# Two more cache buffers for the sample, and a new order around the first conv tiles of an eight-core decoder trunk

## The chip, the cores and the metric

One Trainium2 chip, all 8 cores. Each core runs the same program on its own prompt and its own 16 samples; nothing passes between cores. The metric is the device time in microseconds of the slowest core, as the median of several runs.

## What is computed

Two layers of a decoder trunk, for a prompt group and a sample group that share the weights. Layer 0, cut to what matters here:

```python
p  = rmsnorm(x) @ w_in_even                      # z_a, its gate, z_b
za = p[:, :D_A] * sigmoid(p[:, D_A:2*D_A])
ya = silu(layernorm(causal_dwconv(za, w=31)))    # mixer A
yb = einsum(multiscale_pool(zb), pool_b_w)       # mixer B, windows 2, 4, 8, 16
x  = x + concat(ya, yb) @ w_out_even
x  = x + cross_attn(rmsnorm(x), mem_k, mem_v, wq, wo)   # 4 heads, 256 memory tokens
x  = x + swiglu(rmsnorm(x))
```

Layer 1 has another mixer and the same attention and SwiGLU; a last RMSNorm follows. The prompt has 2048 tokens on each core. Each sample is one token with a cache of its own: keys and values of 256 tokens by 1024, in both layers.

## The kernel before

The prompt's 2048 tokens are four tiles of 512 (t = 0 to 3), held channel-first in `xT[t]`. The 16 sample tokens ride beside them in narrow tiles (`S` in keys). Every engine has its own hand-written program; helpers called in the same order on each engine (`pe_in`, `act_in`, `dve_in`, ...) make one stage. Waits are on counting semaphores, and PSUM's 8 banks are handed out in turn: a group of matmuls that gets a bank waits until the work that last used it has read it. One bank is held for the sample's `evs` from the end of the third tile's projection to the output projection of tile 1.

**The start of layer 0.** Tile 0 is loaded in four quarters by SyncE (line 435). GpSimd issues the casting loads of the input weights `Win` (lines 523, 525) and behind them the first half of tile 1's `x` (line 526). Its second half goes through SyncE's queue (line 441), as two quarters. PE forms the mean square of tile 0, then projects it in four column groups c (a, g, z: three matmul groups each; lines 888 and 711). For each c ScalarE takes the sigmoid of g (line 1487) and copies z (line 1494), VectorE makes `za` (line 1998) and the pooled sums (lines 2040 to 2054). The conv of 31 taps is four shifted copies of `za` across partitions: 8 small DMAs for every two channel groups (a half) on SyncE's queue (shifts 0 and 1) and 8 on GpSimd's (shifts 2 and 3), all at line 504 (`put_z4`), then 32 by 4 matmuls for each c (line 915). Each channel group of a conv is read out three times by ScalarE (lines 1520 to 1522). The squares of tile 1, four quarters by ScalarE (line 1394), are taken inside `act_in(0)`: quarters 0 and 1 after z of c = 2, quarter 2 after the sigmoid of c = 3, quarter 3 after z of c = 3. PE sums them (line 805) after the conv of c = 0, 1, and ahead of the last pool matmul (line 924). ScalarE makes the reciprocal root (lines 1427, 1429), VectorE the normed tile (line 1930), and PE's next projection starts with its first eighth (line 888). The tap matrices `CW` are built by VectorE at line 1832 from `w4`, which ScalarE's queue loads ahead of the table `prm` (lines 1299, 1300).

**From tile 2 to tile 3.** After the projection of tile 2, PE does the output projection of tile 1 (8 groups, `pe_out`), the sample's layernorm sums (`pe_ln(S)`), the mean square of tile 3 (`pe_rms`), the pool and conv of tile 2, and the projection of tile 3. VectorE adds tile 1's output to `x` (line 1973) in between the pools g = 1, 2, 3 of tile 2 (two, two and four adds, called from `dve_in`), and only then makes the sample's conv sum (lines 2098 to 2105). ScalarE waits for that sum, makes two small tiles of it (lines 1552, 1553), and then squares tile 3 (line 1413).

**The sample's cache.** In each layer GpSimd streams 4 pieces of `wq_x` (q), 2 pieces of `wo_x` for the prompt (o), 16 key tiles (k), 16 value tiles (v) and 4 pieces of `wo_x` (w) through nine buffers of 512 KB each, in the order written in `CACHE_BUF`, all issued at line 629. A load waits for the reader of what its buffer held before. The loads of the first SwiGLU units (`pool_gu`, line 678) and of `w_down` sit in the same queue between them. PE reads them in steps put between the prompt's attention work: q at line 711, k at line 1082, v at line 1104. The buffers 7 and 8 lie where the second SwiGLU unit's weights go, so `pool_gu(1)` waits for their last values. `KT` and `VT` are the prompt's keys and values; `KT` is last read when the four heads are folded into `G` (`pe_fold_g`), `VT` when they are folded into `VW` (`pe_fold_v`).

Of the kernel before, what the change touches and what calls it, by code (L numbers as in the profile page):

```python
# [16 lines left out]
NS = 16  # L17
# [26 lines left out]
def fold_heads(b):  # L44
# [31 lines left out]
def g_len(g):  # L76
# [134 lines left out]
def build_program():  # L211
# [16 lines left out]
    bs_c = din("bs_c", [1, 4, 128]); w_out_odd = din("w_out_odd", [1, D, D])  # L228
# [10 lines left out]
    with ExitStack() as es:  # L239
        T = Table()  # L240
# [116 lines left out]
        KTs = [[av(r, o, [128, 8, 256], BF16) for r, o in CB[l]] for l in range(2)]  # L357
        Pm = av(W, 38976, [128, 2, 4, 256], BF16)
# [71 lines left out]
        def sp_prog(p):  # L430
# [34 lines left out]
            e.dma_start(out=bsF, in_=bs_c[0].rearrange("h i -> (h i)").partition_broadcast(128)).then_inc(*T.land("d_bs", 0))  # L465
# [40 lines left out]
        def pool_prog(p):  # L506
# [19 lines left out]
            e.dma_start(out=xT[1][:, 0:4, :], in_=x_t[1, :, 0:4, :]).then_inc(*T.land("d_xt1", 0))  # L526
# [6 lines left out]
            for half in range(2):  # L533
                put_z4(p, 0, half, (2, 3), "d_zp%d")
            p.wait_ge("d_z41", (0, 1, 3))
# [76 lines left out]
        def pool_cache(p, l, kind, n):  # L612
            r = cache_buf(kind, n)
            before = cache_before(kind, n)
            if before is not None:
                p.wait_ge(*cache_read(l, *before))
            elif r in (3, 4) and l == 0:
                p.wait_ge("a_lny", (3, 3))
            elif r >= 3:
                p.wait_ge("m_out", ("m%d" % l, 3, 7))  # L620
            if kind == "q":
                dst, src = KTs[l][r], wq_x[l].rearrange("(k p) f -> p k f", p=128)[:, :, n * 256:(n + 1) * 256]
            elif kind == "k":
                dst, src = KTs[l][r], ckt[l, n]
            elif kind == "v":
                dst, src = KV[l][r], cv[l, n]
            else:
                dst, src = KV[l][r], wo_x[l, n * 256:(n + 1) * 256, :].rearrange("(k p) f -> p k f", p=128)
            p.e.dma_start(out=dst, in_=src).then_inc(*T.land("d_kv%d" % r, (kind, l, n)))

        def pool_attn(p, l):
# [24 lines left out]
            for n in range(7):  # L656
                pool_cache(p, l, "v", n)
            pool_gu(p, l, 0)
            for n in range(7, 13):
                pool_cache(p, l, "v", n)  # L660
            pool_gu(p, l, 1)
            for n in range(13, NS):
                pool_cache(p, l, "v", n)
# [4 lines left out]
        def pool_gu(p, l, u):  # L668
            g, f, n = UNITS[u]
            if u == 0:  # L670
                p.wait_ge("m_s", (l, 3, 3, 1))
            if u == 1:
                p.wait_ge("m_so", (l, 6))
            if u >= 2:
                p.wait_ge("m_u", (l, u - 2, S))
            for j, w in enumerate((w_gate, w_up)):
                src = w[l].rearrange("(k p) f -> p k f", p=128)
                p.e.dma_start(out=gu[u % 2][j][:, :, 0:n * 128], in_=src[:, :, f * 128:(f + n) * 128]).then_inc(*T.land("d_gu%d" % (u % 2), (l, u, j)))  # L678
# [10 lines left out]
        def pool_ffn(p, l):  # L689
            for u in range(2, len(UNITS)):  # L690
                if l == 0 and u == LAST:
                    p.wait_ge("d_wsf", 0)
# [21 lines left out]
        def pe_prog(p):  # L714
# [6 lines left out]
            pe_conv(p, 0, (0, 1))  # L721
            pe_rms_parts(p, 1)
            pe_pool(p, 0, (3,))
# [572 lines left out]
        def act_prog(p):  # L1296
            e = p.e
            p.norm = p.norm_s = None
            e.dma_start(out=w4, in_=w4_in[:, :]).then_inc(*T.land("d_w4", 0))
# [10 lines left out]
            act_conv(p, 0, (0, 1))  # L1310
            act_rstd(p, "mix0", 1)
            act_pooly(p, 0, (3,))
# [168 lines left out]
        def act_in(p, t, sample=None):  # L1481
            e = p.e
            for c in range(4):
# [4 lines left out]
                if t == 0 and c == 3:  # L1488
                    act_sq_part(p, 1, 2)
# [12 lines left out]
                if t == 0 and c >= 2:  # L1502
                    for s in ((0, 1), (3,))[c - 2]:
                        act_sq_part(p, 1, s)
# [315 lines left out]
        def dve_prog(p):  # L1820
# [10 lines left out]
            p.wait_ge("d_w4", 0)  # L1831
# [18 lines left out]
            for t in (1, 2):  # L1850
                if t == 1:
                    dve_out(p, "m0", 0)
# [26 lines left out]
            p.wait_ge("d_bs", 0)  # L1879
# [103 lines left out]
        def dve_in(p, t):  # L1983
# [30 lines left out]
            for g in (range(1, 4) if t else (3,)):  # L2014
                dve_pool(p, t, g)
                if t >= 2:
                    dve_out(p, "m0", t - 1, ((0, 2), (2, 4), (4, 8))[g - 1])
# [535 lines left out]
```

## Time and profile before

| | us |
|---|---|
| median of 3 runs (slowest core) | 1762.93 (1762.84 to 1763.31) |
| the profiled execution, its own time | 1765.31 |
| its span on the slowest core, core 6 | 1763.8 |
| spans of the other cores | 1751.0 to 1762.0 |
| TensorE (PE) busy on core 6 | 1707.4 (97% of the span) |
| VectorE, ScalarE, GpSimd busy | 843.6, 557.5, 165.2 |

The span runs from the first to the last instruction. PE's busy time counts matmuls also at half clock, so what PE loses stands in two places: its idle time (56 us), and the stretches where the granted clock is below 1.00. The profile names for each idle stretch of an engine what ended it. DMA queues are software ones (GpSimd, q0) and hardware ones (SyncE and ScalarE, q1 and q10).

### The profile page before, as it was taken

The page shows a single profiled execution, that of the slowest core. Times are in us where ns is not written, and L with a number is a line of the kernel's source. Part 1 is how long each engine was busy: PE and PEld are TensorE (multiplying, and loading weights), DVE is VectorE, ACT ScalarE, POOL GpSimd, SP SyncE. Part 2 cuts the span into 40 slices and gives each one's busy share as a digit, 9 for nine tenths or more (in the row PEclk, how much of TensorE's full clock was granted, in tenths as well). Part 3 has the DMA queues.
Part 4 walks back from the last instruction along what each step waited for, and adds up shares of the span by engine and source line. Part 5 has one row for each costly group of instructions (what it writes and reads, how often), then busy time and mean ns, then how long its engine had stood idle before and what let it go on. Part 6 is the DMA issues. An engine that isn't in the chain of part 4 may idle for free.

```text
span 1763.8 us, 28937 instructions; the slowest of 8 cores (1751.0 to 1763.8 us)
## 1 busy us (share of the span) xinstructions
PE 1707.4 (97%) x10964; PEld 826.5 (47%) x10964; DVE 843.6 (48%) x1480; ACT 557.5 (32%) x971; POOL 165.2 (9%) x263
## 2 busy tenths in 40 slices
PE   6898999999999999999999999999999999999997
PEld 2454454444445455444444445444444444444444
DVE  4555666564432422332487775656445224134246
ACT  3764766544111011011212214555431110110144
POOL 2322212011101000000100000110100000000000
PEclk9999999999999999999999999999999999999998
DMA  9984478868464614420630003695947122231013
GB/s 186 207 157 111 110 110 123 139 111 132 62 95 75 105 19 78 72 37 1 108 49 3 1 1 55 90 172 99 146 82 108 27 32 51 37 42 31 1 50 143
DMA packets 108805, 143.59 MB, mean 81 GB/s; under 512 B 7248, under 2 KB 78544, under 8 KB 107232
## 3 DMA queue, kind: packets, MB, share of 16 engines
q0 software_dynamic: 93552, 116.76, 42.1%
q1 hardware_dynamic: 13152, 22.45, 4.2%
q10 hardware_dynamic: 1968, 2.54, 0.4%
q8 instruction: 91, 1.49, 0.4%
q14 instruction: 42, 0.34, 0.1%
HBM read 226.84 MB, written 14.58 MB: 137 GB/s over the span
## 4 chain that ended last, share of the span: by engine, by line
PE 86%; DMA 7%; ACT 3%; DVE 2%; issue 1%; POOL 1%; SPq 0%; DVEq 0%; ACTq 0%; POOLq 0%
PE pb L711 84%; DMA xT<-x_t 2%; DMA W<-cv 2%; DMA xT<-wk_x 1%; DMA W<-wq_x 1%; PE pb L995 1%; ACT hA L1413 1%; DMA xT<-wv_x 1%; PE pb L1082 0%; DVE xT L1973 0%; PE pb L1104 0%; ACT W L1522 0%; SPq L504 0%; DMA W<-W 0%; PE pb L1292 0%
## 5 line engine op out<-in xcount | busy, mean ns | idle before, releaser
L711 PE MATMUL pb<-hA,slots 128*128 128x512 bf16 x3920 | 857.2, 379 | 1.4 <-DVE hA L1930 0.7
L711 PEld LDWEIGHTS pb<-hA,slots 128*128 128x128 bf16 x3920 | 380.9, 98 | 456.7 <-issue 6.0
L711 PE MATMUL pb<-W,slots 128*128 128x512 bf16 (+2 forms) x1760 | 364.7, 367 | 0.4 <-DVE W L2261 0.4
L2261 DVE TENSOR_TENSOR W<-W,pb 128x512 bf16<-128x512 f32 x168 | 115.5, 688 | 456.9 <-PE pb L711 428.3
L1688 ACT ACTIVATE W<-pb 128x512 f32<-128x512 f32 x168 | 100.2, 597 | 649.6 <-PE pb L711 649.5
L711 PEld LDWEIGHTS pb<-W,slots 128*128 128x128 bf16 x1760 | 166.8, 98 | 186.2 <-issue 0.6
L2282 DVE TENSOR_TENSOR xT<-xT,pb 128x512 f32<-128x512 f32 x248 | 169.1, 686 | 109.4 <-PE pb L711 109.4
L711 PE MATMUL pb<-slots,hA 128*128 128x512 bf16 x640 | 145.8, 382 | 0.6 <-ACT sm L1435 0.3
L1930 DVE SCALAR_TENSOR_TENSOR hA<-xT,prm,W 128x512 bf16<-128x512 f32 x128 | 87.7, 746 | 45.1 <-ACT W L1429 45.1
L1973 DVE TENSOR_TENSOR xT<-xT,pb 128x512 f32<-128x512 f32 x128 | 83.6, 682 | 44.8 <-PE pb L711 44.5
L711 PEld LDWEIGHTS pb<-slots,hA 128*128 128x128 bf16 x640 | 61.0, 98 | 74.4 <-issue 7.2
L1413 ACT ACTIVATE hA<-xT 128x4096 bf16<-128x4096 f32 x22 | 79.5, 3621 | 17.5 <-DVE xT L2282 11.0
L2139 DVE TENSOR_REDUCE sm<-pb 128x2 f32<-128x512 f32 x64 | 43.1, 684 | 44.6 <-PE pb L711 44.5
L711 PE MATMUL pb<-slots 128*128 128x512 bf16 x256 | 58.9, 387 | 0.0
L711 PE MATMUL pb<-W,hA 128*128 128x512 bf16 x256 | 56.0, 379 | 0.0
L678 POOL DMA_DIRECT2D slots<-w_gate x16 | 14.2, 888 | 357.3 <-PE pb L711 356.8
L711 PE MATMUL pb<-hA,ones_rms 128*128 128x512 bf16 (+2 forms) x160 | 36.9, 376 | 5.7 <-ACT hA L1413 4.2
L2154 DVE TENSOR_SCALAR W<-W,sm 128x256 bf16<-128x256 f32 x128 | 38.1, 360 | 6.1 <-DVE sm L2149 5.7
L504 POOL DMA_DIRECT2D W<-W x64 | 34.2, 542 | 57.9 <-DVE W L1998 57.8
L711 PEld LDWEIGHTS pb<-W,hA 128*128 128x128 bf16 x256 | 25.0, 98 | 30.4 <-issue 0.4
L711 PEld LDWEIGHTS pb<-slots 128*128 128x128 bf16 x256 | 24.7, 99 | 29.5 <-issue 3.0
L1585 ACT ACTIVATE W<-pb,sm 128x256 f32<-128x256 f32 x64 | 35.3, 568 | 5.5 <-DVE sm L2144 5.5
(279 smaller groups left out, 1245.8 us busy)
## 6 DMA issues: line engine op xcount, KB each, us to landing
W<-cv POOLq DMA_DIRECT2D x24, 512.0 KB, 10.5
slots<-w_gate POOLq DMA_DIRECT2D x12, 768.0 KB, 10.1
slots<-w_up POOLq DMA_DIRECT2D x12, 768.0 KB, 13.8
slots<-w_down POOLq DMA_DIRECT2D x6, 1536.0 KB, 22.2
y_t<-xT SPq DMA_DIRECT2D x7, 1024.0 KB, 3.9
W<-ckt POOLq DMA_DIRECT2D x12, 512.0 KB, 17.2
hA<-ckt POOLq DMA_DIRECT2D x12, 512.0 KB, 22.1
xT<-x_t POOLq DMA_DIRECT2D x5, 1024.0 KB, 17.4
```

Of the source, the lines that this page charges most:

```text
L504: p.e.dma_start(out=Z4[32 * s:32 * s + 32, c0:c0 + 2, j, 0:n], in_=za[32 * j:32 * j + 32, c0:c0 + 2, s:s + n]).then_inc(*T.land(kind % hal ...
L711: inst = p.e.matmul(out, lhsT=l, rhs=r, start=start and i == 0, stop=stop and i == n - 1)
L995: i = e.transpose(out=bf(b)[:, j * 128:(j + 1) * 128], in_=Pn[l][s % 2][:, h, mc * 128:(mc + 1) * 128], identity=ident_b[:])
L1413: i = p.e.activation(out=hbuf(n, t)[:, ks, :], in_=xT[t][:, ks, :], func=AF.Square)
L1585: e.activation(out=Pun[r][:, h, :], in_=bk(("s", l, t, s, h // 2))[:, (h % 2) * 256:(h % 2) * 256 + 256], func=AF.Exp, bias=sm2[r][:, h:h ...
L1688: p.e.activation(out=silu_buf(p, l), in_=bk(("g", l, f, t))[:, :], func=AF.Silu).then_inc(*T.tick("a_silu", (l, f, t), frees=("g", l, f, t)))
L1930: i = p.e.scalar_tensor_tensor(out=hbuf(n, t)[:, k, :], in0=xT[t][:, k, :], scalar=prm[:, g0 + k:g0 + k + 1], in1=rstd_of(n, t), op0=ALU.m ...
L1973: p.e.tensor_tensor(out=xT[t][:, oc, :], in0=xT[t][:, oc, :], in1=bk(("out", n, t, oc))[:, :], op=ALU.add).then_inc(*T.tick("v_add", (n, t ...
L2139: inst = e.tensor_reduce(out=sm2[r][:, 2 * i:2 * i + 2], in_=bk(("s", l, t, s, i))[:, :].rearrange("p (h m) -> p h m", m=256), axis=AX.X, ...
L2154: inst = e.tensor_scalar(out=Pn[l][r][:, h, :], in0=Pun[r][:, h, :], scalar1=sm2[r][:, 8 + h:9 + h], scalar2=None, op0=ALU.mult)
L2261: p.e.tensor_tensor(out=act[:, f - g_first(g), t, :], in0=silu_buf(p, l), in1=bk(("u", l, f, t))[:, :], op=ALU.mult).then_inc(*T.tick("v_a ...
L2282: p.e.tensor_tensor(out=xT[t][:, oc, :], in0=xT[t][:, oc, :], in1=bk(("d", l, g, t, oc))[:, :], op=ALU.add).then_inc(*T.tick("v_add", ("d" ...
```

## The change

- `CACHE_BUF` has 11 buffers. Buffer 9 is `KT` and buffer 10 is `VT`, taken once the prompt's last fold has read them; q3 is in buffer 9, and k, v and w go round more buffers. Nine values are issued ahead of `pool_gu(0)` instead of seven, three ahead of `pool_gu(1)`, which now waits for value 8 instead of 6.
- GpSimd issues its half of tile 1's `x` behind the first eight copies of `za`, not ahead of the constants.
- ScalarE squares tile 1 after the read-out of the first two conv groups, quarters 2, 3, 0, 1; PE does the last pool matmul ahead of the mean square, and ScalarE its read-out ahead of the reciprocal root.
- VectorE adds tile 1's output in one piece, after the pools of tile 2 and the sample's conv sum, ahead of the sample's variance. For the last round (t = 3) the adds stay between the pools.
- The semaphores `d_w4` and `d_bs` are merged into `d_prm` and `d_wsf`, so VectorE builds `CW` only once `prm` has landed too.

```diff
 CACHE_BUF = {
-    ("o", 0): 8, ("o", 1): 7, ("q", 0): 0, ("q", 1): 1, ("q", 2): 2, ("o", 2): 3, ("o", 3): 4, ("q", 3): 0,
-    ("k", 0): 1, ("k", 1): 2, ("k", 2): 5, ("k", 3): 6, ("k", 4): 0, ("k", 5): 7, ("k", 6): 8, ("k", 7): 3,
-    ("k", 8): 4, ("k", 9): 1, ("k", 10): 2, ("k", 11): 5, ("k", 12): 6, ("k", 13): 0, ("k", 14): 7, ("k", 15): 8,
-    ("v", 0): 5, ("v", 1): 6, ("v", 2): 1, ("v", 3): 2, ("v", 4): 0, ("v", 5): 7, ("v", 6): 8, ("v", 7): 1,
-    ("v", 8): 2, ("v", 9): 0, ("v", 10): 1, ("v", 11): 2, ("v", 12): 0, ("v", 13): 1, ("v", 14): 2, ("v", 15): 0,
-    ("w", 0): 1, ("w", 1): 2, ("w", 2): 0, ("w", 3): 1,
+    ("o", 0): 8, ("o", 1): 7, ("q", 0): 0, ("q", 1): 1, ("q", 2): 2, ("o", 2): 3, ("o", 3): 4, ("q", 3): 9,
+    ("k", 0): 5, ("k", 1): 6, ("k", 2): 0, ("k", 3): 1, ("k", 4): 2, ("k", 5): 8, ("k", 6): 7, ("k", 7): 3,
+    ("k", 8): 4, ("k", 9): 9, ("k", 10): 10, ("k", 11): 0, ("k", 12): 1, ("k", 13): 2, ("k", 14): 8, ("k", 15): 7,
+    ("v", 0): 5, ("v", 1): 6, ("v", 2): 9, ("v", 3): 10, ("v", 4): 0, ("v", 5): 1, ("v", 6): 2, ("v", 7): 8,
+    ("v", 8): 7, ("v", 9): 9, ("v", 10): 10, ("v", 11): 0, ("v", 12): 1, ("v", 13): 2, ("v", 14): 9, ("v", 15): 10,
+    ("w", 0): 0, ("w", 1): 1, ("w", 2): 2, ("w", 3): 9,
 }
...
+        for l in range(2):
+            for done in (KT, VT):
+                KTs[l].append(done[:, :, :])
+                KV[l].append(done[:, :, :].rearrange("p (c a) b -> p c (a b)", c=2))
...
 # pool_prog
-            e.dma_start(out=xT[1][:, 0:4, :], in_=x_t[1, :, 0:4, :]).then_inc(*T.land("d_xt1", 0))
...
             for half in range(2):
                 put_z4(p, 0, half, (2, 3), "d_zp%d")
+                if half == 0:
+                    e.dma_start(out=xT[1][:, 0:4, :], in_=x_t[1, :, 0:4, :]).then_inc(*T.land("d_xt1", 0))
...
 # pool_cache
+            elif r == 9:
+                p.wait_ge("m_gf", (l, 3, 3))
+            elif r == 10:
+                p.wait_ge("m_vw", (l, 3, 3))
...
 # pool_attn
-            for n in range(7):
+            for n in range(9):
                 pool_cache(p, l, "v", n)
             pool_gu(p, l, 0)
-            for n in range(7, 13):
+            for n in range(9, 12):
                 pool_cache(p, l, "v", n)
             pool_gu(p, l, 1)
-            for n in range(13, NS):
+            for n in range(12, NS):
                 pool_cache(p, l, "v", n)
...
 # pool_gu
             if u == 1:
-                p.wait_ge("m_so", (l, 6))
+                p.wait_ge("m_so", (l, 8))
...
 # pe_prog
             pe_conv(p, 0, (0, 1))
+            pe_pool(p, 0, (3,))
             pe_rms_parts(p, 1)
-            pe_pool(p, 0, (3,))
             pe_conv(p, 0, (2, 3))
...
 # act_prog
             act_conv(p, 0, (0, 1))
+            for s in (2, 3, 0, 1):
+                act_sq_part(p, 1, s)
+            act_pooly(p, 0, (3,))
             act_rstd(p, "mix0", 1)
-            act_pooly(p, 0, (3,))
             act_conv(p, 0, (2, 3))
...
 # act_in
-                if t == 0 and c == 3:
-                    act_sq_part(p, 1, 2)
...
-                if t == 0 and c >= 2:
-                    for s in ((0, 1), (3,))[c - 2]:
-                        act_sq_part(p, 1, s)
...
 # dve_prog
-            p.wait_ge("d_w4", 0)
+            p.wait_ge("d_prm", 0)
...
             for t in (1, 2):
-                if t == 1:
-                    dve_out(p, "m0", 0)
+                dve_out(p, "m0", t - 1)
...
 # dve_in
-                if t >= 2:
-                    dve_out(p, "m0", t - 1, ((0, 2), (2, 4), (4, 8))[g - 1])
+                if t == 3:
+                    dve_out(p, "m0", 2, ((0, 2), (2, 4), (4, 8))[g - 1])
```

## Rows read from the trace of the kernel before

**Rows 1.** Spans of two cores: us, mean granted TensorE clock.

```profile
core 3: 1757.1 us, clock 0.994
core 6: 1763.8 us, clock 0.992
```

**Rows 2.** PE's waits on core 6, whole span: total us, times, longest.

```profile
PE pb L1104 <- DMA W<-cv: 5.9, 4, 2.0
PE pb L915 <- DMA W<-W: 4.7, 2, 4.2
PE pb L711 <- ACT hA L1413: 4.2, 3, 3.1
PE pb L711 <- ACT bS L1553: 3.4, 2, 2.6
PE pb L711 <- DMA W<-wq_x: 2.1, 2, 1.8
```

**Rows 3.** Windows of core 6: PE, PEld, DVE, ACT, POOL busy; PEclk, DMA share, GB/s.

```profile
32.00:36.00 4.00, 4.00 (x20) 1.86 (x19) 2.34 (x5) 1.04 (x2) 3.68 (x7) 1.00 0.98 245
48.00:52.00 4.00, 4.00 (x48) 1.82 (x40) 2.34 (x4) 3.59 (x6) 2.66 (x6) 0.59 0.79 226
...
384.00:388.00 4.00, 3.56 (x18) 1.40 (x19) 3.92 (x7) 1.41 (x1) 0.53 (x1) 0.73 1.00 167
...
1148.00:1152.00 4.00, 4.00 (x14) 1.59 (x13) 0.90 (x3) 2.00 (x2) 1.41 (x3) 0.70 0.99 162
```

**Rows 4.** Timeline of core 6 from tile 2 to 3: start, us, engine, line.

```profile
159.67 2.47 DVE L1973 TENSOR_TENSOR xT<-xT,pb 128x512 f32<-128x512 f32 x4
...
162.88 0.23 DVE L2105 TENSOR_TENSOR aS<-aS,histA 128x64 f32<-128x64 f32 x1 [0.17 <-DVE aS L2100]
...
163.51 3.60 ACT L1413 ACTIVATE hA<-xT 128x4096 bf16<-128x4096 f32 x1
...
167.36 3.56 PE L711 MATMUL pb<-hA,ones_rms 128*128 128x512 bf16 x8 [3.15 <-ACT hA L1413]
```

**Rows 5.** Timeline of core 6, a reader of a value tile in layer 0.

```profile
384.44 0.40 PE L1104 MATMUL pb<-W 128*16 128x256 bf16 x8 [2.02 <-DMA W<-cv]
```

**Rows 6.** Timeline of core 6, the start.

```profile
4.09 4.42 DVE L1832 TENSOR_TENSOR slots<-W 128x4096 bf16<-128x4096 f32 x1 [1.18 <-DMA W<-w_in]
...
11.90 1.61 POOL L525 DMA_DIRECT2D slots<-win_e  x3
...
17.65 5.39 DVE L1930 SCALAR_TENSOR_TENSOR hA<-xT,prm,W 128x512 bf16<-128x512 f32 x8 [9.14 <-ACT W L1429]
...
32.32 4.31 POOL L504 DMA_DIRECT2D W<-W  x8 [17.57 <-DVE W L1998]
...
41.95 0.81 PE L924 MATMUL pb<-W,poolw 128*128 128x512 bf16 x3
42.53 2.00 ACT L1394 ACTIVATE hA<-xT 128x1024 bf16<-128x1024 f32 x2 [4.91 <-DMA xT<-x_t]
...
46.91 5.32 PE L915 MATMUL pb<-W,slots 128*32 128x512 bf16 x64 [4.15 <-DMA W<-W]
...
52.32 0.70 ACT L1520 ACTIVATE hA<-pb,prm 128x512 f32<-128x512 f32 x1
...
55.92 1.28 ACT L1427 ACT_TABLE_LOAD   x1
...
59.64 5.45 PE L888 MATMUL pb<-hA,slots 128*128 128x512 bf16 x24 [1.21 <-DVE hA L1930]
```

**Rows 7.** Landing times on core 6: lines 526, 553 (x halves), 1300 (prm).

```profile
DMA to landing us min/median/max: 29.0/29.0/29.0
...
DMA to landing us min/median/max: 5.7/8.8/12.0
...
DMA to landing us min/median/max: 7.6/7.6/7.6
```

**Rows 8.** PE's wait for the input weights on core 3, 10 to 40 us.

```profile
PE pb L888 <- DMA slots<-win_e: 2.7, 1, 2.7
```

More of the change, by code:

```diff
@@ L464, in sp_prog @@
             e.dma_start(out=wsf, in_=ws_t[:, :, :]).then_inc(*T.land("d_wsf", 0))
-            e.dma_start(out=bsF, in_=bs_c[0].rearrange("h i -> (h i)").partition_broadcast(128)).then_inc(*T.land("d_bs", 0))
+            e.dma_start(out=bsF, in_=bs_c[0].rearrange("h i -> (h i)").partition_broadcast(128)).then_inc(*T.land("d_wsf", 1))
             p.wait_ge("m_u", (0, len(UNITS) - 1, S))
@@ L691, in pool_ffn @@
                 if l == 0 and u == LAST:
-                    p.wait_ge("d_wsf", 0)
+                    p.wait_ge("d_wsf", 1)
                     p.e.affine_select(out=wsf, in_=wsf, pattern=[[0, 4], [1, 128]], compare_op=ALU.is_ge, fill=0.0, base=0,
@@ L1298, in act_prog @@
             p.norm = p.norm_s = None
-            e.dma_start(out=w4, in_=w4_in[:, :]).then_inc(*T.land("d_w4", 0))
+            e.dma_start(out=w4, in_=w4_in[:, :]).then_inc(*T.land("d_prm", "w4"))
             e.dma_start(out=prm[:], in_=prm_in[:, :]).then_inc(*T.land("d_prm", 0))
@@ L1877, in dve_prog @@
             dve_ffn(p, 0)
-            p.wait_ge("d_bs", 0)
+            p.wait_ge("d_wsf", 1)
             p.wait_ge("m_u", (0, len(UNITS) - 1, S))
```

4 rows, old and new, of the table SEMS are left out of this document.

## The prediction

> **What bounds the kernel.** I read the spans of the cores first, then PE's waits, then the granted clock in short windows, then the timeline around each wait. The slowest core is core 6; core 3, on the other die, is 6.7 us behind it [rows 1]. PE is busy 97% of the span, so a gain can only come from PE's idle time or from its half-clock stretches, and the diff adds and removes no matmul. The waits of PE that the diff touches are few [rows 2]: 5.9 us in four waits for value tiles (line 1104), 4.7 us for the copies of `za` ahead of the conv (line 915, one of 4.2), 2.6 us for ScalarE's small sample tiles and 3.1 us for its square of tile 3 (the longest ones in their rows), 2.1 us for `wq_x`. The clock shows a second price: behind such gaps stand windows at 0.59, 0.73 and 0.70 [rows 3]. The level there is the lower one of two (1.2 for 2.4 GHz) for part of the window; 1 minus the granted clock, times 4 us, is the time lost in each: 1.6, 1.1 and 1.2 us.
>
> **From tile 2 to tile 3: the adds behind the sample's sum.** PE has ended the output projection of tile 1 about 2.6 us ahead of the sample's layernorm sums, and both its waits here come from one chain [rows 4]. VectorE finishes the sample's conv sum at 163.1 (162.88 + 0.23), because eight adds stand ahead of it. Four adds take 2.47, so eight take 4.9. With them behind, the sum is ready at 158.2, ScalarE's small tiles at 158.6, its square of tile 3 (3.60) at 162.2. PE gets to the mean square at about 161.6 (167.36 less its wait of 3.15, less the 2.6 before it), waits some 0.6, and starts at 162.2: 5.2 earlier than 167.36. The eight matmuls took 3.56 there at low clock; a full-rate one takes about 0.22 and all eight 1.9, so 1.7 more comes back once the idle is gone. **Together 6.9.** It is on PE's path and hides behind nothing. What is late next: the moved adds end at 163.1, and the last group of the projection needs the bank of the first add. That group starts at about 159.5 (161.3 less eight matmuls), the first add ends at 158.9. Bounds: nothing gained if PE stalls on banks instead, 7.5 if the square's wait goes too. VectorE needs the adds done before it norms tile 3, which waits for PE's mean square anyway.
>
> **The cache: two more buffers.** q3 waited for the reader of q0 and landed late: PE stood 1.8 of the 2.1 in one place [rows 2], and with q3 in `KT` it is issued right behind q2, as `KT` is free by then. The values from v7 on waited for readers of v2 and v3, just used; now v7 and v8 use buffers that keys 14 and 15 left, and v9 on have the queue's whole round. k0 and k1 wait for the mixer's output in place of readers of q, which is earlier. All of the 5.9 and the 2.1 [rows 2] is in reach, and the low clock behind the two gaps: 1.1 and 1.2 [rows 3]. What is late next: `pool_gu(1)` now stands ahead of v12, and a load in this stretch came 2.02 late even with its buffer free for a while [rows 5]; I keep 0.5 for each layer, between 0 and 2.0. **5.9 + 2.1 + 2.3 - 1.0 = 9.3.** The bounds are 10.3 and, if the queue's rate rather than the buffers sets the landing of the values, the q3 part alone, 2.1 + 1.2 = 3.3.
>
> **The start: copies first, squares later.** Conv groups 0 and 1 could start when the first pool matmuls end, at 42.8 (41.95 + 0.81), and started at 46.91 [rows 6]. The copies on GpSimd's queue stood behind 1 MB of `x`; with that behind them, I take the wait of 4.15 as gone. At full clock the two groups take 5.32 less the 1.6 of the window at 0.59 [rows 3], so PE is through at 46.5. But the squares are now behind ScalarE's read-outs. Two groups' read-outs took 3.6 (52.32 to 55.92), 1.8 each, so the second ends at 48.3. Four squares at 1.0 (2.00 for two) end at 52.3, where before three of the four were hidden in the projection. PE has the last quarters' six matmuls to do: 1.3 at full clock, 2.6 at half. Then 3.7 from the table load to the first matmul of tile 1's projection (55.92 to 59.64): 57.3 or 58.6, against 59.64. The gap of 4 us ahead of the squares is as long as the one that went, so I expect the low clock too, now over the mean square and the conv of groups 2 and 3 (3.7 at full rate). **I take 1.0**, with 2.3 and a loss of 0.6 as bounds. In short, the stall does not go, it moves from the copies to the squares. SyncE's queue and its quarters of `x` keep their order. GpSimd's half is issued at about 37 (32.32 + 4.31 and one more) and not at 13.5. Its second batch of copies waits for the last `za`, which comes earlier as the sigmoid has no squares ahead, and lies behind that half; conv groups 2 and 3 come past 54 and cover it.
>
> When does the half land? Nearest rows [rows 7]: a like half took 5.7 alone and 12.0 as the second of two, and this one took 29.0 behind the weight loads. Eight small copies are ahead of it and SyncE's 1 MB beside it, so I take 12, landing at 49; it is needed at 50.3 (third square). 29.0 stays as the far end: 66.
>
> **The merged semaphores.** `CW` now waits for `prm`, which lands 7.6 after its issue at 1.5 [rows 7], so it runs from 9.1 to 13.5 instead of from 4.09 [rows 6]. VectorE's next large work is at 17.65 [rows 6], so it costs nothing; the cover is 4 us wide, and beyond that each us of `prm` is one of start. `CW` now lies over GpSimd's issues of the last weight loads. Those took 0.54 each with VectorE idle (1.61 for three), and 0.54 each in the copies (4.31 for eight) while VectorE worked 2.34 of 4 us [rows 3, 6]. So I put the overlap at nothing. The Trainium skill, GPSIMD Engine Reference, 1. Specifications, says that GpSimd shares its SBUF interfaces with VectorE and contends with VectorE's instructions of two SBUF inputs, which `CW` is. By that rule the weight loads would come later by up to the overlap; the trace does not agree so far, for issues of this kind.
>
> **The sum.** 6.9 + 9.3 + 1.0 = 17.2, against the profiled execution: its span of 1763.8 becomes 1746.6. That execution's own time was 1765.31, 2.4 above the median of the runs, 1762.93; the same 17.2 off the median gives **1745.7**. Core 3 may become the slowest: with the 6.9, no start gain and half of the cache's 9.3 it would end at 1757.1 - 11.6 = 1745.5 in the same execution, level with core 6. So other cores hold the gain back by little.
>
> **Rivals.**
> - *The values stay late.* The software queue moves one tile after another, and more buffers don't make it faster. For it: the 2.02 wait came right after another, a stream short of rate. Against it: the window there shows 167 GB/s with the DMA full, and earlier issue is just what such a queue lacks. The cache then gives 3.3 to 6: 1749 to 1752. Chance 0.17.
> - *The half of x lands late.* Each us past 50.3 costs one. Landing at about 58 gives 1753, the far end of 66 gives 1761. Chance 0.10.
> - *The same, to the other side.* It turns the sign when the half lands later than 50.3 + 17.2, and slower by over 0.2% past 71, which is 34 after its issue, or beyond the longest row; squares, mean square and the projection of tile 1 all stand behind it, 1767 or more. Chance 0.04.
> - *PE stalls on banks in the output projection of tile 1*, its last group waiting for the first add: the 6.9 shrinks to little, 1752. Against it are 0.6 us of slack. Chance 0.06.
> - *GpSimd is held by CW.* PE's first projection waited 2.7 for these weights on core 3 [rows 8]; another 2.7 gives 1748. The skill's rule above is this mechanism. Chance 0.07.
> - *Nothing reaches the slowest core*: low-clock stretches come in other places as idle shifts, and the slowest core changes. 1761 or so, chance 0.04.
>
> My forecast has the remaining 0.52, with its own range of 1741 to 1749. The range of 8 in 10 takes in the first, the bank and the CW rivals and most of the late half: 1739 to 1756. A measurement of this kernel can tell about 0.2% (3.5 us) from no change. Faster by more than that: 0.52 + 0.17 + 0.10 + 0.06 + 0.07 = 0.92; within it 0.04; slower 0.04.
>
> **What would show it.** On core 6 after: the conv at line 915 with no wait near 43; a wait of some 4 us at line 805 for ScalarE's squares (line 1394), with the windows behind it below 1.00; tile 1's projection near 58.6. Near 160 no wait for the sample's tiles, under 1 us for the square of tile 3, and all windows of 160 to 172 at 1.00. No wait for `wq_x`, and at line 1104 under 1 us in each layer. I am wrong if the waits at line 1104 are still over 3 us in total, if the squares wait for DMA and not for ScalarE, or if PE waits for banks ahead of line 1973's adds.

## The result, and the profile after

The change runs in 1760.42 us (median of 15 runs) beside 1762.93 for the kernel before: a ratio of 0.998, 95% interval 0.997 to 0.9989. By the ratio that is some 3.5 us faster. I had forecast 17.2 us and 1745.7, with a range up to 1756, so the prediction is wrong. In a second comparison the ratio was 0.9972 (0.9957 to 0.9986). Medians here count every run, while ratios leave out disturbed executions, in which some cores ran at a lower clock; where these were too many, no ratio or no median is given.

Spans of the cores in the change's profile:

```profile
core 2: 1754.0 us, clock 0.995
...
core 5: 1744.2 us, clock 0.996
core 6: 1755.0 us, clock 0.995
```

This execution took 1756.91, the shortest of its runs, and the profile before came from one of 1765.31, above its median. The difference of the two spans of core 6, 8.8 us, overstates the gain. So I read the two traces by stretches, as a mean over eight cores. Each stretch runs between the first matmuls of two stages on PE's timeline:

- *start*: from tile 0's first pool matmul to tile 1's projection
- *adds*: from the sample's projection to tile 3's projection
- *q, k*: from the sample's first `wq_x` matmul to the transposes of its probabilities, both layers together
- *values*: from those transposes to the sample's output projection, both layers together

```
us, mean over 8 cores (lowest to highest core)
             start                adds   q, k    values
before       15.5 (12.4 to 17.7)  34.8   181.1   150.0 (147.6 to 152.1)
change       19.1 (16.7 to 19.8)  28.4   179.7   147.0 (144.0 to 150.5)
difference   +3.6                 -6.4   -1.4    -3.0
```

Everything else differs little: the mean end falls by 6.7, the four stretches account for 7.2. The adds gave nearly what I forecast, the cache about half, and the start has the wrong sign. The waits of PE on core 6, after, against [rows 2] (line 814 is 805 of before, 924 is 915, 1113 is 1104, 720 is 711):

```profile
PE pb L814 <- ACT hA L1405: 11.9, 6, 4.6
...
PE pb L1113 <- DMA W<-cv: 4.5, 2, 2.6
PE pb L924 <- DMA W<-W: 2.8, 1, 2.8
...
PE pb L720 <- DVE xT L1978: 1.2, 1, 1.2
```

The wait for `wq_x` is gone, and so is the one for the small sample tiles ahead of the mean square; of the wait for the square of tile 3 some 1.2 us is left, in the row of line 1978 (see below). Value tiles still cost 4.5 us, in two waits and not four. The first row holds two new waits, behind the first conv.

**The start**, from the timeline of core 6 after (columns as in [rows 6]):

```profile
31.86 5.98 SPq L508 DMA_DIRECT2D W<-W  x8
...
32.50 4.32 POOL L508 DMA_DIRECT2D W<-W  x8 [19.02 <-DVE W L2003]
...
36.81 0.57 POOL L539 DMA_DIRECT2D xT<-x_t  x1
...
37.89 2.22 SPq L445 DMA_DIRECT2D xT<-x_t  x2
...
42.11 0.81 PE L933 MATMUL pb<-W,poolw 128*128 128x512 bf16 x3
...
45.68 3.64 PE L924 MATMUL pb<-W,slots 128*32 128x512 bf16 x64 [2.77 <-DMA W<-W]
...
50.59 0.70 ACT L1528 ACTIVATE W<-pb,prm 128x512 bf16<-128x512 f32 x1
51.16 3.90 ACT L1405 ACTIVATE hA<-xT 128x1024 bf16<-128x1024 f32 x4
54.26 0.59 PE L814 MATMUL pb<-hA,ones_rms 128*128 128x512 bf16 x2 [4.62 <-ACT hA L1405]
...
58.06 1.28 ACT L1438 ACT_TABLE_LOAD   x1 [2.42 <-PE pb L814]
...
61.77 4.57 PE L897 MATMUL pb<-hA,slots 128*128 128x512 bf16 x20
```

Read it from the bottom. Tile 1's projection starts at 61.77, where it started at 59.64 before; on core 6 the stretch grew by 2.0, from 17.7 to 19.7. PE stood 4.62 us for ScalarE's squares, which ran for 3.90 us once the last read-out of conv group 1 was out of the way at 51.2. And the conv still waited 2.77 for the copies. The late ones are SyncE's last: the landing times of its eight copies, then of GpSimd's eight:

```profile
DMA to landing us min/median/max: 2.3/2.9/8.1
...
DMA to landing us min/median/max: 2.1/2.4/3.0
```

GpSimd's all land within 3.0, as hoped. SyncE's copy of 37.2 takes 8.1 and ends at 45.3; GpSimd's half of `x` had gone out at 36.81, and SyncE's own quarters followed at 37.89. `x_held`, below, shows that these loads made it late. The low clock also moved, from the window at 48 to 52 [rows 3] to the two behind the new stall:

```profile
52.00:56.00 4.00, 1.39 (x4) 0.41 (x5) 0.00 (x0) 3.64 (x5) 0.04 (x1) 0.85 1.00 253
56.00:60.00 4.00, 4.00 (x45) 1.39 (x47) 0.00 (x0) 1.93 (x2) 4.00 (x6) 0.72 0.66 177
```

The Trainium skill, DMA: Bandwidth & Descriptors, Queues, rings and completion order, says that each DMA engine takes turns packet by packet between the queues that have work. By that rule a copy on one queue is slowed by a load on another, however the queues are ordered in themselves; the 8.1 agrees.

**Tile 2 to tile 3**, the timeline of core 6 after, against [rows 4]:

```profile
161.09 0.22 DVE L2110 TENSOR_TENSOR aS<-aS,histA 128x64 f32<-128x64 f32 x1 [0.17 <-DVE aS L2105]
161.24 4.86 DVE L1978 TENSOR_TENSOR xT<-xT,pb 128x512 f32<-128x512 f32 x8
...
161.72 3.60 ACT L1424 ACTIVATE hA<-xT 128x4096 bf16<-128x4096 f32 x1
...
164.01 0.35 PE L720 MATMUL pb<-bS,ones_ln 128*128 128x16 bf16 x8
...
165.57 1.89 PE L720 MATMUL pb<-hA,ones_rms 128*128 128x512 bf16 x8 [1.22 <-DVE xT L1978]
```

The adds take 4.86 behind the sample's sum, the square follows at once, and the mean square's eight matmuls take 1.89 where they took 3.56. The profile puts the 1.22 us left down to an add, since the bank that it reads came free last: the seventh of the eight adds ends at 165.50. But the square ends at 165.32 (161.72 + 3.60), and PE starts 0.25 behind that, just as before (167.11 and 167.36). So what PE waits for is still the square, and the bank adds nothing that can be seen.

**The values**, GpSimd's timeline of core 6 after, in layer 0. `KT<-cv` is value 9, `VT<-cv` value 10, then 11, the two loads of `pool_gu(1)`, and 12 and 13:

```profile
366.96 0.56 POOL L638 DMA_DIRECT2D KT<-cv  x1 [2.78 <-PE pb L1113]
371.30 0.54 POOL L638 DMA_DIRECT2D VT<-cv  x1 [3.78 <-PE pb L1113]
371.83 0.54 POOL L638 DMA_DIRECT2D W<-cv  x1
378.35 0.89 POOL L687 DMA_DIRECT2D slots<-w_gate  x1 [5.99 <-PE pb L1113]
379.56 0.88 POOL L687 DMA_DIRECT2D slots<-w_up  x1 [0.31 <-issue]
380.43 1.11 POOL L638 DMA_DIRECT2D W<-cv  x2
```

And PE's two next value steps, 11 and 12:

```profile
392.15 0.40 PE L1113 MATMUL pb<-W 128*16 128x256 bf16 x8
395.11 0.40 PE L1113 MATMUL pb<-W 128*16 128x256 bf16 x8 [2.57 <-DMA W<-cv]
```

Value 12 is issued at 380.43 and lands 14.5 us later, at 394.9; PE waits 2.57 for it. Ahead of it GpSimd had stood 5.99 us, held by `pool_gu(1)`, which wants value 8 read, and then issued that unit's two loads of 512 KB each. The hold itself left the DMA engines no idle time to speak of, as the loads issued earlier were still moving; a DMA share of about 1.00 or more is a full one. Windows of core 6 after (columns as in [rows 3]; the hold lasts from 372.4 to 378.35):

```profile
370.00:380.00 10.00, 10.00 (x94) 4.86 (x93) 3.51 (x6) 5.46 (x5) 2.41 (x4) 1.00 1.10 166
380.00:390.00 10.00, 10.00 (x61) 4.49 (x60) 7.71 (x12) 1.96 (x1) 2.60 (x5) 1.00 1.14 151
```

In windows of 2 us from 366 to 396 the DMA share is never under 0.97. In a queue that is full like this, what counts is the order: at 166 GB/s the unit's 1.05 MB takes some 6.3 us (an estimate from the row), and all of it now goes ahead of value 12.

### The profile page after: what moved, and what is told of

Its sections match the earlier page's. It is cut to its first block, busy times and chain, and to the rows that moved or that the text cites. A ratio compares the mean times of both kernels' runs of the same rounds, so it can differ in the third digit from the quotient of the medians.

```text
span 1755.0 us, 28930 instructions; the slowest of 8 cores (1744.2 to 1755.0 us)
## 1 busy us (share of the span) xinstructions
PE 1703.0 (97%) x10964; PEld 825.2 (47%) x10964; DVE 842.3 (48%) x1480; ACT 557.8 (32%) x971; POOL 165.6 (9%) x263
## 4 chain that ended last, share of the span: by engine, by line
PE 86%; DMA 4%; ACT 4%; DVE 3%; issue 2%; POOL 0%; SPq 0%; DVEq 0%; ACTq 0%; POOLq 0%
PE pb L720 82%; DMA W<-cv 2%; PE pb L1004 1%; DMA xT<-x_t 1%; DMA xT<-wk_x 1%; DMA xT<-wv_x 1%; PE pb L1091 0%; DVE hA L2034 0%; DMA W<-W 0%; PE pb L897 0%; DVE hA L2032 0%; ACT hA L1424 0%; ACT L1498 0%; PE pb L1113 0%; DVE hA L1935 0%
## 5 line engine op out<-in xcount | busy, mean ns | idle before, releaser
L508 POOL DMA_DIRECT2D W<-W x64 | 34.3, 544 | 55.0 <-DVE W L2003 55.0
L720 PEld LDWEIGHTS pb<-slots 128*128 128x128 bf16 x256 | 24.3, 98 | 28.3 <-issue 0.9
L1591 ACT ACTIVATE W<-pb,sm 128x256 f32<-128x256 f32 x64 | 35.3, 567 | 5.3 <-DVE sm L2149 5.0
## 6 DMA issues: line engine op xcount, KB each, us to landing
slots<-w_in_odd POOLq DMA_DIRECT2D x10, 512.0 KB, 10.6
```

The lines of the kernel that those rows point to most:

```text
L508: p.e.dma_start(out=Z4[32 * s:32 * s + 32, c0:c0 + 2, j, 0:n], in_=za[32 * j:32 * j + 32, c0:c0 + 2, s:s + n]).then_inc(*T.land(kind % hal ...
L720: inst = p.e.matmul(out, lhsT=l, rhs=r, start=start and i == 0, stop=stop and i == n - 1)
L1591: e.activation(out=Pun[r][:, h, :], in_=bk(("s", l, t, s, h // 2))[:, (h % 2) * 256:(h % 2) * 256 + 256], func=AF.Exp, bias=sm2[r][:, h:h ...
```

## The experiments

A name stands for a kernel. "The start part" is the moved half of `x`, the late squares and the new order of the last pool matmul and the mean square. Timed results are at the end of the section.

**The parts by themselves.** `no_start` is the change less the start part:

```diff
             for half in range(2):
                 put_z4(p, 0, half, (2, 3), "d_zp%d")
-                if half == 0:
-                    e.dma_start(out=xT[1][:, 0:4, :], ...)
...
-            pe_pool(p, 0, (3,))
             pe_rms_parts(p, 1)
+            pe_pool(p, 0, (3,))
...
-            for s in (2, 3, 0, 1):
-                act_sq_part(p, 1, s)
-            act_pooly(p, 0, (3,))
             act_rstd(p, "mix0", 1)
+            act_pooly(p, 0, (3,))
```

(and the half of `x` and the squares back where they were). 

> The change with its start part undone (half of x ahead of the copies, squares inside the projection, mean square ahead of the last pool, as before); adds, buffers and merged semaphores stay. Theory: the start part costs 3.4 us on every core and the other two parts give 6.4 and 4.4; then this is 10.8 below the kernel before and 3 to 4 below the change, and the stretch from the first conv of tile 0 to the projection of tile 1 is 12.8 us again. Rival (the late squares only moved a loss that comes anyway, by low clock behind): within 1 us of the change, the stretch still near 16.

`adds_only` is `no_start` with `CACHE_BUF`, the values' order and `pool_gu(1)`'s wait of before. 

> Of the change only the eight adds of tile 1's output behind the sample's sum, and the merged semaphores. Theory: the stretch from the sample's projection to the projection of tile 3 is 6 to 6.5 us shorter on every core, everything else as before: 6 to 6.5 below the kernel before (ratio 0.9965). Rival (the gain is given back where the sample or tile 3 is next awaited): under 3 us.

`cache_only` is `no_start` with `dve_out` of before. 

> Of the change only the eleven buffers with their orders, and the merged semaphores. Theory: 4 to 5 us below the kernel before (ratio 0.9975), with waits for value tiles of 2 to 5 us still there. Rival (my forecast of 9.3 was right and the start part takes from it): 9 us, waits under 1 us in each layer.

`start_only` is the change with both the cache and `dve_out` of before. 

> Of the change only the start part and the merged semaphores. Theory: 3.4 us above the kernel before (ratio 1.002), all of it between the first conv of tile 0 and the projection of tile 1. Rival (my forecast): 1 us below.

Ratios: `adds_only` 0.9963, `start_only` 1.0024, `cache_only` 0.9996 (0.9982 to 1.001), `no_start` 0.9967. The adds' theory holds: the stretch is 28.4 and nothing is given back. The start part alone makes the kernel slower, by 4.2 us, and its stretch is 18.6. The cache alone could not be told from nothing: its q, k stretch is 1.4 shorter, as in every kernel with the new buffers, but the values took 149.2, hardly less than the 150.0 of before. My expectation for it (2 to 5 us of waits left, 4 to 5 us gained) was about right in the waits, which came to 0.4 to 5.8 us a core, and too hopeful in the time. `no_start` did come 3.6 us less in the start than the change (15.5 against 19.1), but value waits of up to 7.9 us on its core 0 (values 156.3) hid it.

**What costs in the start.** `squares_only` keeps the late squares and the new order of pool and mean square, with the half of `x` issued where it was. 

> The change with GpSimd's half of x issued ahead of the constants, as before; the squares stay behind the read-outs. Theory: the late squares alone make the loss: first conv to projection of tile 1 near 16 us as with the change, and the conv's wait for the copies as before. Rival (the moved load makes it): the stretch is back to 13.

The stretch is 17.8, PE's wait for squares on core 6 is 4.9 us, and the conv's wait for copies 1.6. So the squares and the order that goes with them carry most of the loss, 17.8 against a mean of 14.6 for the kernels with the old start and 19.3 for those with the new one (below), though from one profile.

`x_held` puts waits for the first sixteen copies ahead of all loads of tile 1's `x`:

```diff
                 if half == 0:
+                    p.wait_ge("d_z40", (0, 1, 3))
+                    p.wait_ge("d_zp0", (0, 3, 3))
                     e.dma_start(out=xT[1][:, 0:4, :], ...)
...
                     if t == 0 and half == 0:
+                        p.wait_ge("d_z40", (0, 1, 3))
+                        p.wait_ge("d_zp0", (0, 3, 3))
                         for s in (2, 3):
```

> The change with both queues' loads of tile 1's x held until the sixteen first copies of za have landed. Theory: the copies came late because these loads moved beside them; they now land within 3 us, all by 40.5, and the conv starts with no wait for them near 42.8. Its gain goes back into later squares (x lands past 50). Rival (small copies between partitions take 6 to 8 us here whatever stands beside them): the wait of 2.8 stays.

The sixteen copies' landing times on core 6, and then PE's waits there from 30 to 66 us:

```profile
DMA to landing us min/median/max: 2.2/2.8/3.4
```

```profile
PE pb L818 <- ACT hA L1409: 5.2, 1, 5.2
PE pb L901 <- DVE hA L1939: 0.5, 1, 0.5
```

So the loads beside them did make the copies late, and the conv now starts with no wait. That was forecast of the change itself; and with it granted, the stretch is still 19.1. The next rows show why: the squares begin when the read-outs end, at 47.24, and do not wait for `x`.

```profile
46.67 0.69 ACT L1532 ACTIVATE W<-pb,prm 128x512 bf16<-128x512 f32 x1
47.24 4.16 ACT L1409 ACTIVATE hA<-xT 128x1024 bf16<-128x1024 f32 x4
```

`sq_between` spreads the squares over the read-outs:

```diff
-            act_conv(p, 0, (0, 1))
-            for s in (2, 3, 0, 1):
-                act_sq_part(p, 1, s)
+            for s in (0, 1):
+                act_sq_part(p, 1, s)
+            act_conv(p, 0, (0,))
+            act_sq_part(p, 1, 2)
+            act_conv(p, 0, (1,))
+            act_sq_part(p, 1, 3)
```

> The change with squares 0 and 1 of tile 1 ahead of the first conv group's read-outs, square 2 ahead of the second's, square 3 behind them. Theory: what the start part costs is ScalarE's four squares in a row behind the read-outs; GpSimd's half of x has landed at 45, two squares are done by 47, and the stretch from the first conv to tile 1's projection is 2.5 to 3.5 us shorter than with the change. Rival (it is the late landing of x, or the bank that the read-outs hold up): under 1 us.

The stretch is 16.7, 2.4 less than with the change: just short of what I expected, far from the rival's 1. There is no ratio for it, and it is one profile.

**What costs in the values.** I first held the queue's rate to be the limit: it moves some 170 GB/s there with all DMA engines busy. `gu_late`, on `no_start`, issues the first two SwiGLU units behind all values:

```diff
-            pool_gu(p, l, 0)
-            for n in range(9, 12):
-                pool_cache(p, l, "v", n)
-            pool_gu(p, l, 1)
-            for n in range(12, NS):
+            for n in range(9, NS):
                 pool_cache(p, l, "v", n)
-            pool_dn(p, l, 0)
+            pool_gu(p, l, 0)
+            pool_gu(p, l, 1)
             for n in range(4):
                 pool_cache(p, l, "w", n)
+            pool_dn(p, l, 0)
```

> The change with its start part undone, and the weights of the first two SwiGLU units issued behind value 15 in place of behind values 8 and 11, with the last wo_x pieces ahead of w_down. Theory: the last values wait for the queue's rate (it moves some 170 GB/s from 367 to 420 us and had stood empty ahead of that), and 2 MB of weights needed only 100 us later stand before them; then the 3 to 4 us of waits for value tiles in both layers together go to under 0.5 on every core, with 1 to 2 of low clock: 4 to 5 us below the same kernel without it, 10 or more below the kernel before (ratio 0.994). Rival (the values are late because their buffers come free late): the waits stay at 2.5 us or more.

It is slower, 1.0085. I had thought these weights were needed 100 us later. PE's waits on core 6 from 350 to 440 us tell otherwise:

```profile
PE pb L717 <- DMA slots<-w_up: 9.4, 1, 9.4
```

The first SwiGLU groups run inside the sample's steps, from 378 on. But no value is waited for any more.

`gu1_part`, on `no_start`, loads an eighth of the second unit (`ks = 1 if u == 1 else 8` row blocks); the rest is left out, so that unit computes with what lay in the buffers. 

> The change with its start part undone, and of the second SwiGLU unit's weights only the first of eight row blocks loaded (the rest is left out, so that unit computes with what lay there). Theory (the queue's rate): with 0.9 MB less in the stretch all waits for value tiles are gone on all cores, in both layers; the stretch from the sample's transposes to its output projection is 71.5 to 72 us in place of 74.9. Rival (late buffers, or the issuing itself): waits of over 2 us stay.

No value wait on any core, values at 144.0 on each of them. So 144.0 is the two stretches without a stall, and the kernel before had stood 6.0 us above it on the mean and 8.1 on core 6. GpSimd stood at `pool_gu(1)` here too, for 5.97 us on core 6. So that hold does not make value 12 late by itself; the bytes issued ahead of it do.

`v12_first`, on `no_start`, moves one load:

```diff
             pool_gu(p, l, 0)
-            for n in range(9, 12):
+            for n in range(9, 13):
                 pool_cache(p, l, "v", n)
             pool_gu(p, l, 1)
-            for n in range(12, NS):
+            for n in range(13, NS):
```

> The change with its start part undone, and value 12 issued ahead of the second SwiGLU unit's weights in place of behind them. Theory (the queue's rate): the wait for value 12 goes, and one of 1 to 3 us for that unit's weights comes near 392 in its place; end within 2 us on the mean of the cores. Rival (an order that can be repaired): both waits under 0.5, 3 to 4 us gained.

My theory fell, and the rival held: no wait for value 12, none for the unit's weights, on any core; values 144.0, with every byte still loaded. Three more kernels tested this with timing: `v12_timed` is the same kernel, `change_v12` the change with this edit alone, `cache_v12` is `cache_only` with it.

> The change with its start part undone and value 12 ahead of the second SwiGLU unit's weights, now timed. Theory (one misplaced value): no waits for values again, cores within 8 us of each other, 13 us below the kernel before (ratio 0.9925, at most 0.994), faster than both kernels. Rival (the first look was a lucky execution): ratio 0.996 as without the new place, waits for values back.

> The change itself with value 12 ahead of the second SwiGLU unit's weights and nothing else. Theory: 3.5 us slower than without the start part and 3 to 4 faster than the change: ratio 0.9945, stretches of 72.0 us from the sample's transposes to its output projection in both layers. Rival: ratio 0.997 as the change.

> Of the change only the eleven buffers and the merged semaphores, with value 12 ahead of the second SwiGLU unit's weights. Theory (one misplaced value): 7 to 9 us below the kernel before, ratio 0.9955, near my forecast of 9.3 for this part. Rival: 2 to 4 us, ratio 0.998, as the buffers alone with the change's order.

All three theories held against their rivals. `v12_timed` gained more than expected, and `change_v12` is 6 to 8 us below the change (0.9936 against 0.9972 and 0.998), where I had expected 3 to 4. GpSimd's timeline of `v12_timed`, core 6:

```profile
366.75 0.54 POOL L637 DMA_DIRECT2D VT<-cv  x1 [3.78 <-PE pb L1112]
367.28 1.11 POOL L637 DMA_DIRECT2D W<-cv  x2
373.82 0.89 POOL L686 DMA_DIRECT2D slots<-w_gate  x1 [5.43 <-PE pb L1112]
374.95 0.88 POOL L686 DMA_DIRECT2D slots<-w_up  x1 [0.24 <-issue]
375.82 0.56 POOL L637 DMA_DIRECT2D W<-cv  x1
```

Values 11 and 12 go out together at 367.28, ahead of the unit's weights, where in the change value 12 went out behind them. The unit's weights now land 12.3 and 15.2 after their issue, at 386.1 and 390.2, and PE takes them up without a wait from 388.15:

```profile
387.61 0.61 PE L1112 MATMUL pb<-W 128*16 128x256 bf16 x16
388.15 7.08 PE L719 MATMUL pb<-hA,slots 128*128 128x512 bf16 x31
```

**The change and the best rest, once more,** side by side. 

> The change with its start part undone, once more, beside the change itself on the same chip. Theory: 0.998 of the change, since its cores lose 3.4 us less in the start. Rival: the spread of the cores by chance waits hides it, and the two can't be told apart.

 

> The change itself, once more, beside the kernel without its start part. Theory: ratio to before 0.998, and its start stretch 3 to 4 us longer on the mean of the cores. Rival (the first profile was a chance): the stretch within 1.5 us of before.

Their start stretches were 13.3 and 19.0, their ratios 0.9958 and 0.9972 with intervals that overlap. The start stretches differ by 5.7, more than the 3 to 4 that I expected; in the total the rival of `no_start_again` holds, as value waits hide the difference. All timed results:

```
              median    before beside   ratio    95% interval       start  values, lowest to highest core
change        1760.42   1762.93         0.998    0.997 to 0.9989    19.1   144.0 to 150.5
change_again  1762.1    1766.34         0.9972   0.9957 to 0.9986   19.0   144.0 to 152.7
start_only    1770.35   1766.7          1.0024   1.0014 to 1.0034   18.6   145.7 to 153.4
adds_only     1760.23   1766.7          0.9963   0.9949 to 0.9977   15.2   145.5 to 153.9
cache_only    -         1766.7          0.9996   0.9982 to 1.001    14.8   144.9 to 154.8
no_start      1759.68   1766.7          0.9967   0.9951 to 0.9982   15.5   145.3 to 156.3
no_start_again 1759.79  1766.34         0.9958   0.9941 to 0.9975   13.3   144.8 to 152.3
gu_late       1777.73   1763.59         1.0085   1.0072 to 1.0099   14.4   165.1 to 173.6
cache_v12     1756.0    1766.46         0.9951   0.9938 to 0.9964   14.6   143.9 to 144.0
change_v12    1753.66   1766.46         0.9936   0.9923 to 0.9948   20.3   143.9 to 144.0
v12_timed     1748.91   1766.46         0.9908   0.9894 to 0.9922   14.5   143.9 to 144.0
```

`v12_timed`, the change less its start part and with value 12 moved, is the version that beats both, the kernel before and the change: 1748.91, by its ratio 16 us below the kernel before.

## Why the prediction was wrong, step by step

**The adds: right.** Forecast 6.9 on core 6, measured 34.6 - 28.3 = 6.3 there and 6.4 on the mean. The missing 0.6 is in PE's wait for the square, 1.22 where I let it wait 0.6. PE got there 3.05 behind the sample's sum and not 3.4 (164.36 against 161.31), and I left out the 0.25 from the square's end to PE's start. The bank rival did not come: the bank is named last but was free before PE could start.

**The cache: one term mis-sized, and it was the deciding one.** The rows I began with hold. On core 6 the values stood 8.1 above the stall-free 144.0, for which I had taken 5.9 and 1.1 of low clock, 7.0, and q, k gave 2.5 there (182.2 to 179.7) for my 2.1 + 1.2 = 3.3: together 10.6 for my 10.3. With value 12 in its place the part alone brings 1766.46 × 0.0049 = 8.7 us, near the 9.3. What failed is "`pool_gu(1)` now stands ahead of v12 ...; I keep 0.5 for each layer, between 0 and 2.0". I had seen the place. I priced it by a past wait of 2.02 with a free buffer, and not by what goes ahead of value 12, whose buffer is free too: the unit's two loads, 1 MB, in a queue that is full from 366 on. Value 12 lands 14.5 after its issue and is late, where in `v12_timed` it lands at 382.4, 5 us ahead of its use. Over the eight profiles of kernels with the change's order the values averaged 148.3, so the place costs 4.3 us in both layers together on the mean core, just past my bound of 4.0 (2.0 a layer), and more on the slowest: 0.9972 or 0.998 against 0.9936 of `change_v12` is 6 to 8 us. The part as a whole gave 4.4 us on the mean core, inside its bounds of 3.3 and 10.3, but on the slowest core `cache_only` gave 0.7 (interval -1.8 to 3.2), below them. The rival "the values stay late" had the size on the mean and half of the mechanism: the queue is full, as it says. But its rate is not a limit by itself, and more buffers do help, as `v12_first` moved the same bytes in a better order and PE waited for none of them.

**The start: wrong sign.** I took a gain of 1.0 and got a loss: in the first pair of profiles 2.0 us on core 6 itself and 3.6 on the mean. Kernels with the start of before averaged 14.6 in ten profiles, those with the change's whole start 19.3 in four, and `change_v12` against `v12_timed` is 0.9936 / 0.9908, or 4.9 us. Three things failed in it.
- "I take the wait of 4.15 as gone." It was 2.77, on account of the last copies on SyncE's queue, which the forecast left as they were; GpSimd's half, newly at 36.81, moves beside them, and so do SyncE's quarters. `x_held` shows that these loads make the wait; it held both, so it does not tell their shares.
- The baseline. Core 6 was the worst of eight in this stretch (17.7, against a mean of 15.5 and a lowest of 12.4), because its copies were late. PE's waits for copies on cores 0, 2 and 6 of before:

```profile
PE pb L915 <- DMA W<-W: 5.0, 2, 4.0
PE pb L915 <- DMA W<-W: 0.4, 1, 0.4
PE pb L915 <- DMA W<-W: 4.7, 2, 4.2
```

On cores 0 and 6 the first half of `x` landed at 42.5, beside the copies, and core 6's copies took 6.6 to 9.8; on core 2 it landed at 35.9, and the copies took 2.9 to 4.6. A wait of 0.4 can't give 4 back, but all cores pay for the squares.
- The stall's size. I had it between 57.3 and 58.6 for a conv that starts at 42.8, so 14.5 to 15.8. `x_held`, where nothing is waited for but ScalarE, needs 58.2 - 41.76 = 16.4 (its projection starts at 58.2). Its read-outs and squares last as I said; the mean square, the table load and what follows took a little more each.

"The stall does not go, it moves" was the right sentence. Set against the mean core, whose stretch of 14.6 leaves 13.8 behind the pool matmuls, my own 14.5 to 15.8 would have been a loss of 0.7 to 2.0.

**The half of `x` late: no.** It landed 8.2 after its issue, at 45.0, ahead of my 49. The squares on core 6 began behind the read-outs and ran without a stop (3.90 us for four; 4.16 in `x_held`, where the half landed at 49.3), so both rivals on it fall.

**The merged semaphores: nothing, as said.** `CW` ran from 8.60 to 13.03, and VectorE's next large work came at 17.86 (17.65 before), released by ScalarE and not by `CW`. Over it GpSimd issued the weight loads:

```profile
8.60 4.43 DVE L1838 TENSOR_TENSOR slots<-W 128x4096 bf16<-128x4096 f32 x1 [5.68 <-DMA prm<-prm_in]
...
10.07 1.09 POOL L527 DMA_DIRECT2D slots<-win_e  x2 [7.11 <-DMA xT<-x_t]
...
11.14 1.61 POOL L529 DMA_DIRECT2D slots<-win_e  x3
```

Five issues at 0.54 each, as with VectorE idle. The Trainium skill's rule on shared interfaces (GPSIMD Engine Reference, 1. Specifications), which I gave a rival, would have made them longer; the trace does not agree for DMA issues. Nor did the weights land later: on core 6 the last of them took 20.8 from its issue, against 22.6 before.

**The sum and its base.** I subtracted 17.2 from one core of one execution. The terms from waits for DMA were partly that core's luck: core 6 was highest of eight in two of the stretches that I costed. The metric is the slowest of eight cores, each with its own luck in every run, so a repair of one such wait on one core lets another take its place. The rival "nothing reaches the slowest core" had 1761 at 0.04, and the result lies there, but not by its mechanism: the start and value 12 account for it. The parts close: -6.5 (`adds_only`), -8.7 (`cache_v12`) and +4.9 (start) make -10.3, and `change_v12` measured -11.3. The change itself measured -3.5 and -4.9; the place of value 12, 6 to 8 us, is the difference between it and `change_v12`, and so no check of its own.

What stays open: the moved half of `x` by itself. `squares_only` at 17.8 against 19.3 suggests 1.5 us, but that is one profile, and the start stretch of one and the same program differed by 2.2 between two profiles.

## What to carry to other kernels

When loads change places in a queue that is full, count for each load the bytes that now go ahead of it, even where its own buffer is free: 1 MB ahead of one ready load cost 4.3 us on the mean core, most of the 6.0 that the missing buffers had cost. Read a wait for DMA on all cores before you count it as a gain; the adds' stretch, where PE waits for engines, was 28.3 to 28.7 on all eight cores after the change and could be subtracted (34.3 to 35.3 before), while the start's was 12.4 to 17.7 before. One wait for DMA is a draw, and its mean and the slowest core's share are two numbers. If work leaves a place where it was hidden, take its full cost first and only then what it makes room for.

## What the runs showed of the hardware

- With no wait for DMA left, the values' stretches took 143.9 to 144.0 us on all eight cores in all five kernels of that kind, where they had differed by up to 11 us (145.3 to 156.3 in `no_start`). All of that spread came from DMA landings.
- A stop of PE of 2.57 us for value 12 is followed by a window at 0.57. Core 6 after, from 392 to 404 us:

```profile
392.00:396.00 4.00, 1.43 (x21) 0.56 (x20) 0.69 (x1) 0.00 (x0) 1.45 (x2) 1.00 1.02 163
396.00:400.00 4.00, 4.00 (x13) 1.43 (x11) 0.00 (x0) 1.55 (x2) 0.72 (x1) 0.57 1.02 172
```

The wait thus cost some 2.57 + (1 - 0.57) × 4 = 4.3 us. Part of the second window is at the lower of the clock's two levels, 1.2 GHz.
- A copy of 67.5 KB inside the chip's memory landed 2.2 to 3.4 us after its issue when the loads of `x` were held back (`x_held`, core 6), and 8.1 when a load of `x` on another queue had been issued just before (the change, core 6).
- The kernel before had medians from 1762.93 to 1766.7 us in five sets of runs on different occasions and on more than one chip, as wide as the change's whole effect. Only ratios to runs of the same set could tell it.
